# Mixture-of-experts blocks as pairs of one 128-row and one 64-row pass in a hybrid decoder step

### Which function is being tuned?

```python
gsel = argmax(h @ w_rg + b_rg)                     # 1 of 4 groups per token
top_i = top 2 of the 8 experts of that group       # weights: softmax of the two, times the group's
y[token] = sum over its 2 experts of
    weight * ((silu(h @ w_gate[e]) * (h @ w_up[e])) @ w_down[e])   # 1024x512, 1024x512, 512x1024
out = x + y
```

### What was edited?

The block table has two kinds of places. In each pair, p = 0 is a *heavy* place of up to 128 rows and p = 1 a *light* place of up to 64 rows. An expert with 1 to 64 assignments takes one light block, one with 65 to 128 takes one heavy block, and more take heavy blocks and a light one as the rest asks. The number of pairs is the larger of the number of heavy blocks and half of all blocks, rounded up; light blocks that are over go to heavy places. Places left empty still run, with the last expert's matrices.

In the heavy pass nothing changes. In the light pass the gate product goes to PSUM partitions 0 to 63 and the up product to 64 to 127, step by step in turn; the same holds for the two halves of down. Copies, gathers and stores of the light pass have 64 rows. `y_scr` grows from 48 to 64 blocks of 128 rows, so `stage_mix` has 16 fills in place of 12.

```diff
-MAXB = 50
+MAXH = 32
+COLS = 2 * MAXH + 1
+LIGHT = 64
...
-    m.y_scr = nc.dram_tensor("y_scratch", [(MAXB - 2) * P, D], F32, kind="Internal").ap()
+    m.y_scr = nc.dram_tensor("y_scratch", [2 * MAXH * P, D], F32, kind="Internal").ap()
```

TensorE, the light pass of `stage_experts`:

```diff
+                    b = i * 2 + 1
+                    pe.wait_ge(g_landed[1], i * 16 + 16)
+                    pe.wait_ge(u_landed[1], i * 16 + 16)
+                    pe.wait_ge(S["xT_ready"], b * 2 + 2)
+                    pe.wait_ge(S["silu_done"], b + 1)
+                    for k in range(KD):
+                        for side, bank, w, sem in ((low, g_ps, wg[1], "gate_done"), (high, u_ps, wu[1], "up_done")):
+                            mm = nc.tensor.matmul(bank[side, :], xT[:, 1, k, 0:LIGHT], w[:, k, :],
+                                                  start=(k == 0), stop=(k == KD - 1))
...
+                    turn_x(0, 0)
+                    pe.wait_ge(S["hid_ready"], b + 1)
+                    turn_hid()
+                    turn_x(0, 1)
...
+                    for k in range(4):
+                        for half, side in enumerate((low, high)):
+                            mm = nc.tensor.matmul(y_ps[side, half, :], hidT[:, 1, k, 0:LIGHT],
+                                                  wd[1][:, k, 512 * half:512 * (half + 1)],
+                                                  start=(k == 0), stop=(k == 3))
```

VectorE and ScalarE in the same stage (r is 128 or 64):

```diff
+                nc.vector.memset(x[high, 1, :], 0.0).then_inc(S["x_padded"], 1)
...
-                        nc.vector.tensor_tensor(hid, u_ps, gated, ALU.mult).then_inc(S["hid_ready"], 1)
+                        nc.vector.tensor_tensor(hid[0:r], u_ps[side], gated[side], ALU.mult).then_inc(S["hid_ready"], 1)
...
-                        nc.vector.tensor_copy(hidT[:, p], h_ps).then_inc(S["hidT_ready"], 1)
+                        nc.vector.tensor_copy(hidT[:, p, :, 0:r], h_ps[:, :, 0:r]).then_inc(S["hidT_ready"], 1)
...
+                            nc.scalar.activation(gated[high], g_ps[low], ACT.Silu).then_inc(S["silu_done"], 1)
```

`stage_route`: `upto_mask` and its two GpSimd instructions go. The end positions come from five shifted additions, the owners of the places from a small matrix product, and the rows from a longer chain (cut to its shape; 11 instructions of 32 elements stand at the last "..."):

```diff
-                step(nc.vector.tensor_tensor(ends_by, upto_mask, bcast(blocks.unsqueeze(1), [P, NE, NE]), ALU.mult))
-                step(nc.vector.tensor_reduce(ends, ends_by, AX.X, ALU.add))
-
-                step(nc.vector.tensor_tensor(owner_by, bcast(count_f[:, 0:MAXB].unsqueeze(2), [P, MAXB, NE]),
-                                             bcast(ends.unsqueeze(1), [P, MAXB, NE]), ALU.is_ge))
-                step(nc.vector.tensor_reduce(owner, owner_by, AX.X, ALU.add))
...
+                step(nc.vector.tensor_tensor(over.rearrange("p e j w -> p e (j w)"), bcast(cnt.unsqueeze(2), [P, NE, 18]),
+                                             bcast(by64[:, 0:18].unsqueeze(1), [P, NE, 18]), ALU.is_gt))
...
+                for i in range(5):
+                    src, dst = sums[i % 2], sums[1 - i % 2]
+                    step(nc.vector.tensor_tensor(dst[:, :, 16:16 + NE], src[:, :, 16:16 + NE],
+                                                 src[:, :, 16 - 2 ** i:16 + NE - 2 ** i], ALU.add))
...
+                dve.wait_ge(S["owners_counted"], 1)
+                step(nc.vector.tensor_copy(owner, owners))
...
+                step(nc.vector.tensor_tensor(small, row, bcast(limit.unsqueeze(1), [P, T, NE]), ALU.is_gt))
+                step(nc.vector.tensor_tensor(small, small, bcast(jump.unsqueeze(1), [P, T, NE]), ALU.mult))
+                step(nc.vector.tensor_tensor(row, row, small, ALU.add))
+                step(nc.vector.tensor_tensor(row, row, bcast(first_heavy.unsqueeze(1), [P, T, NE]), ALU.add))
```

More of the change, by code:

```diff
@@ L2091, in stage_route @@
         e2, s2, pg = (sb(x, [P, T]) for x in ("e2", "s2", "pg"))
-        blocks, ends, start = (sb(x, [P, NE]) for x in ("blocks", "ends", "start"))
         before = sb("before", [P, T + 1, NE])
-        over = sb("over", [P, NE, 9])
-        ends_by = sb("ends_by", [P, NE, NE])
+        over = sb("over", [P, NE, 9, 2])
+        blocks = sb("blocks", [P, 2, NE])
+        sums = [sb(f"sums{i}", [P, 2, 16 + NE]) for i in range(2)]
+        ends = sums[1][:, :, 16:16 + NE]
+        first = sb("first", [P, 2, NE])
+        limit, jump, early = (sb(x, [P, NE]) for x in ("limit", "jump", "early"))
+        shifted_ends = sb("shifted_ends", [P, 3, NE])
+        on_expert = sb("on_expert", [P, 3, NE])
+        end_of = sb("end_of", [P, 3])
+        begun = sb("begun", [NE, 3, MAXH])
         row = sb("row", [P, T, NE])
+        small = sb("small", [P, T, NE])
         dest = sb("dest", [P, 2, T])
[L2098 to L2101, removed]
+        owner = sb("owner", [P, 3, MAXH])
+        pairs_by = sb("pairs_by", [P, MAXH])
+        total, pairs, shift = (sb(x, [P, 1]) for x in ("total", "pairs", "shift"))
         dest_i = sb("dest_i", [P, 2 * T], I32)
@@ L2128, in _ @@
                 step(nc.gpsimd.memset(valid, 1.0))
[L2129 to L2133, removed]
+                nc.gpsimd.affine_select(out=valid[:, NT:T], in_=valid[:, NT:T], compare_op=ALU.is_ge, fill=0.0,
+                                        base=NB - 1, pattern=[[0, 1]], channel_multiplier=-1).then_inc(S["consts"], 1)
             @block.scalar
@@ L2149, in _ @@
                                  start=True, stop=True).then_inc(S["ranked"], 1)
+                pe.wait_ge(S["begun_ready"], 1)
+                nc.tensor.matmul(owners.rearrange("p w c -> p (w c)"), m.ones[0:NE, :], begun.rearrange("p w c -> p (w c)"),
+                                 start=True, stop=True).then_inc(S["owners_counted"], 1)
                 pe.wait_ge(S["one_hots_ready"], 1)
@@ new lines, in _ @@
+                step(nc.vector.tensor_copy(m.n_pairs, pairs))
+                step(nc.vector.tensor_tensor(first, ends, blocks, ALU.subtract))
+                dve.wait_ge(S["owners_counted"], 1)
+                step(nc.vector.tensor_copy(owner, owners))
+                of_light, of_heavy, of_late = owner[:, 0], owner[:, 1], owner[:, 2]
+                step(nc.vector.tensor_scalar(pairs_by, of_heavy, float(NE), None, ALU.is_equal))
+                step(nc.vector.tensor_tensor(of_late, of_late, of_heavy, ALU.subtract))
@@ L2286, in _ @@
                 sp.wait_ge(x_landed[1], 16)
-                first, second = (nc.values_load(m.block_expert[0:1, p:p + 1], engines=(CE.SP,), min_val=0,
-                                                max_val=NE - 1) for p in range(2))
-                load_expert(sp, m, 2, first, 0)
+                heavy, light = expert_of(0, 0), expert_of(0, 1)
+                load_expert(sp, m, 2, heavy, 0)
                 for w in range(3):
-                    load_expert(sp, m, w, second, 1)
+                    load_expert(sp, m, w, light, 1)
                 with sp.Fori(1, n) as i:
@@ new lines, in _ @@
+                    mm.then_inc(S["up_done"], 1)
+                    pe.wait_ge(x_landed[1], i * 16 + 16)
+                    turn_x(1, 0)
+                    pe.wait_ge(S["hid_ready"], b + 1)
+                    turn_hid()
+                    turn_x(1, 1)
+                    pe.wait_ge(S["hidT_ready"], b + 1)
+                    pe.wait_ge(d_landed[0], i * 16 + 16)
+                    pe.wait_ge(S["y_copied"], b * 2 + 1)
+                    for half in range(2):
+                        for k in range(4):
+                            mm = nc.tensor.matmul(y_ps[:, half, :], hidT[:, 0, k, :],
+                                                  wd[0][:, k, 512 * half:512 * (half + 1)],
+                                                  start=(k == 0), stop=(k == 3))
+                        mm.then_inc(S["down_done"], 1)
```

164 lines of the change are left out of this document (103 added, 61 removed).

### What does the profiler show before the change?

How to read it: one execution, slowest core, us unless ns; L and a number is a source line. 1 busy time by engine, 2 the same in 40 slices (tenths; PEclk the granted TensorE clock), 3 DMA queues, 4 the chain that set the end, 5 groups by cost and what they waited for, 6 DMA issues and landing times. The chain is left out here.

```text
span 3423.4 us, 34603 instructions
## 1 busy us (share of the span) xinstructions
PE 3093.3 (90%) x13590; PEld 2128.8 (62%) x13590; DVE 980.4 (29%) x1843; ACT 579.4 (17%) x1310; POOL 535.2 (16%) x544
## 2 busy tenths in 40 slices
PE   7999999994699999999999889999995999999993
PEld 4556776772477777787787778888553444444441
DVE  3222222224333443443444332221123101111113
ACT  2111111110022222222222231111000111011110
POOL 3212112222222221231222110000000000000002
PEclk9999999996699999999999779999996999999997
DMA  5002002006010110110000155610215988888874
GB/s 205 7 10 87 22 16 69 29 28 220 22 25 1 26 26 1 26 26 22 5 26 26 55 179 173 207 32 21 103 50 204 359 313 311 320 312 313 318 288 167
DMA packets 155413, 398.13 MB, mean 116 GB/s; under 512 B 10587, under 2 KB 93787, under 8 KB 142943
## 3 DMA queue, kind: packets, MB, share of 16 engines
q1 hardware_dynamic: 143406, 353.19, 29.4%
q0 software_dynamic: 7264, 26.28, 2.1%
q10 hardware_dynamic: 4608, 16.78, 1.2%
HBM read 327.47 MB, written 68.95 MB: 116 GB/s over the span
## 5 line engine op out<-in xcount | busy, mean ns | idle before, releaser
L438 PE MATMUL at_p<-ring,hT 128*128 128x512 f32 x1152 | 531.9, 610 | 1.6 <-PEq L2476 1.6
L996 PE MATMUL dn_p<-hT,ring 128*128 128x344 f32 x1536 | 481.0, 459 | 5.0 <-DVE dn_rs L1320 5.0
L438 PEld LDWEIGHTS at_p<-ring,hT 128*128 128x128 f32 x1152 | 304.3, 273 | 161.0 <-issue 80.6
L996 PEld LDWEIGHTS dn_p<-hT,ring 128*128 128x128 f32 x1536 | 282.1, 193 | 127.2 <-DVE dn_rs L1320 6.5
L2365 PE MATMUL ex_y_ps<-ring,ex_hidT 128*128 128x512 f32 x512 | 228.1, 598 | 13.1 <-DVE ex_hidT L2390 13.1
L1764 PE MATMUL mx_prod<-hT,ring 128*128 128x256 f32 (+1 forms) x1024 | 234.9, 383 | 2.9 <-PEq L2476 2.9
L2346 PE MATMUL ex_ps_g<-ring,ex_xT 128*128 128x512 f32 x512 | 226.7, 596 | 0.9 <-DVE ex_xT L2377 0.9
L2350 PE MATMUL ex_ps_u<-ring,ex_xT 128*128 128x512 f32 x512 | 224.9, 592 | 0.0
L1764 PEld LDWEIGHTS mx_prod<-hT,ring 128*128 128x128 f32 x1024 | 195.6, 191 | 31.6 <-issue 3.1
L2387 DVE TENSOR_TENSOR ex_hid<-ex_ps_u,ex_gated 128x512 f32<-128x512 f32 x32 | 22.1, 692 | 650.6 <-PE ex_ps_u L2350 650.6
L2346 PEld LDWEIGHTS ex_ps_g<-ring,ex_xT 128*128 128x128 f32 x512 | 97.9, 191 | 124.2 <-issue 124.2
(11 more groups left out here) (375 smaller groups left out, 4000.1 us busy)
## 6 DMA issues: line engine op xcount, KB each, us to landing
ring<-in_w_e_gate SPq DMA_DIRECT2D x32, 2048.0 KB, 8.7
ring<-in_w_e_up SPq DMA_DIRECT2D x32, 2048.0 KB, 7.9
ring<-in_w_e_down SPq DMA_DIRECT2D x32, 2048.0 KB, 9.2
ring<-in_w_in SPq DMA_DIRECT2D x13, 2048.0 KB, 14.1
y_scratch<-tails SPq DMA_DIRECT2D x12, 2048.0 KB, 8.5
ring<-in_w_in SPq DMA_DIRECT2D x32, 512.0 KB, 6.6
y_scratch<-ex_y ACTq DMA_DIRECT2D x32, 512.0 KB, 8.9
ring<-in_cache_swa_kv SPq DMA_DIRECT2D x6, 2048.0 KB, 13.8
```

Of the source, the lines that this page charges most:

```text
L438: mm = nc.tensor.matmul(bank, perm_tokens(m.hT, g, t, k), weights[:, k, :], start=(k == 0), stop=(k == KD - 1))
L996: mm = nc.tensor.matmul(bankp[j][:, 0:C3], weights[:, k, WPOS[part], :], m.hT[:, k, j * C3:(j + 1) * C3], start=(k == 0), stop=(k == KD - 1))
```

### How fast was the old version?

| | |
|---|---|
| median of 3 runs | 3436.6 us (3434.82 to 3437.76) |
| the profiled execution's own time | 3425.55 us |
| its span from first to last instruction | 3423.4 us |
| mean granted TensorE clock | 0.944 |
| TensorE busy | 3093.3 us, 90% of the span |
| VectorE / ScalarE / GpSimd busy | 980.4 / 579.4 / 535.2 us |
| moved by DMA | 398.13 MB, mean 116 GB/s |

### Faster or slower?

New time over old: 0.958, so faster.

The changed kernel took 3290.7 us (median of 4 runs, 3285.6 to 3294.8) beside 3437.2 for the kernel before (median of 4), a ratio of 0.958 (95% interval 0.956 to 0.960). A second comparison of the same kernel, 5 runs beside 9, gave 3287.3 and 0.956 (0.954 to 0.958). The forecast was 3281.5, with bounds of its own from 3271 to 3292 and a range that reached up to 3312.

A forecast was written before the change was run, and what follows sets the result against it. TensorE was taken to bound the experts, DMA engines next. Sixteen pairs save 158 us and routing adds 2.8, so -155: 3270.5 from the profiled execution, 3281.5 with 11 us carried along; own bounds 3271 to 3292, range reaching 3312.

The forecast's parts named there:

- The overlap: Light pass: two 64-column products at two column positions take the time of one; 9.87 us saved per pass, 158 in all.
- The loads: Expert stage: 14.2 MB per 36.8 us pair needs 385 GB/s; the DMA engines keep up and TensorE never waits.
- the tenth that I read from 46 us at 425 GB/s: Start of expert stage: loads in line moved 425 GB/s for 46 us, covering the needed 385 with a tenth to spare.
- The routing: Routing chain before the first gather: replaced instructions lengthen the path by 2.8 us, bounds +1 and +5.
- The fills: stage_mix: four more DMAs of 2 MB are hidden by TensorE's own work and counted as nothing.
- The pairs: Expert loop: 16 heavy and 16 light blocks make 16 pairs as before; rival of a 17th pair +37 us, chance 0.02.
- I count nothing, bounds -1 and +1: Last light pass: result copies come together (+0.6 us), its half-length store saves about as much; net zero.
- my sum: Whole kernel: -158 us for sixteen pairs and +2.8 for the routing chain make -155.
- I carried 11 us along as an offset: Whole kernel: profiled execution, 3425.55 us, lay 11 under the 3436.6 median; added to 3270.5 to forecast 3281.5.
- Wide positions don't overlap: Rival, light passes: 64-column products run one after another, nothing saved, new waits and routing added: 3447 us; chance 0.04.
- The clock falls: Rival, light passes: closer short waits drop TensorE to 1.2 GHz and the gain is gone, near 3440 us; chance 0.02.
- that division gave 370 GB/s: Rival, expert loads: 315 / 0.85 as the DMA ceiling makes loads the bound, 3296 us, far end 3313; chance 0.14.

The follow-up runs named there:

- extra_load: Changed kernel with one more 2 MB DMA in each of 15 pairs, the light expert's down matrix again, into memory nothing reads: 3309.8 us.
- same_position: Changed kernel with both products of each light pair at the same column position, same interleaved order and waits: 3445.2 us.
- the moved wait: GpSimd starts an even tile's gathers only once both tiles ahead are added; combine 58.9 us on the kernel before, 60.2 on the changed kernel.
- the deep buffers: Changed kernel with nine pairs of row buffers in combine in place of two: 3273.3 us; with six result buffers in place of two as well: 3270.4 us.

### Why was the prediction right, point by point?

- **The overlap.** Right, in mechanism and almost in size. A light pass was to save 9.87 us; a pair takes 37.0 us in place of 46.6, so it saves 9.6, and sixteen of them 153 in place of 158. Silu and `hid` made the way to down 2.87 where 2.93 was worked out. Two things made up the 0.3: I read one block of the pair, p = 0 at 23.34 us, and the other, which the light pass replaced, is 0.09 shorter; and going into and out of the column positions costs 0.09 to 0.16 in four places of a pair (down before a light pass 7.06, gate behind it 6.97, the light products 7.02 and 3.59), 0.5 in all where I had counted 0.20.
- **The loads.** Right: 385 GB/s against 385, no wait of TensorE for `ring` in the steady part. The room was smaller than the tenth that I read from 46 us at 425 GB/s: *extra_load* sustained 410 to 415. The rule in the Trainium skill (DMA: Bandwidth & Descriptors, "Where 436 GB/s comes from") that about 358 GB/s bind between HBM and SBUF is not borne out by this trace, with 385 GB/s over 480 us. I had read it too widely: right above that section the same page of the Trainium skill gives 358 as what each core gets with both cores streaming. This kernel runs on one core.
- **The routing.** +2.8 forecast, +2.8 and +3.1 measured (51.8 us in both traces before, 54.6 and 54.9 after).
- **The fills.** From the first fill to the load of w_o it took 331.8 us with 12 (2075.65 to 2407.42) and 331.6 with 16 (2079.53 to 2411.16): no cost.
- **The pairs.** 256 heavy gate and 256 light gate records: 16 and 16.
- **What I missed.** The step "I count nothing, bounds -1 and +1" for the end. I looked at the last pass and not at what follows it: combine took 6 to 12 us longer in the two pairs of traces. In my sum with the measured terms, -153 for the pairs, +2.8, 1 for a longer first gate product (8.7 us at a mean granted clock of 0.81 before, 9.1 and 10.1 at 0.78 and 0.70 after) and +6 for combine make -143, which is what the second pair of traces shows from the first iota on. The two comparisons of medians give -147 and -150. The 4 to 7 us between are not explained: what combine took in the runs without a trace is not known, and both traced executions of the old kernel were faster than its median.
- **Where luck helped.** From the profiled execution's own time I had 3270.5, and the profiled execution after took 3294.8, 24 us more: 12 of them in combine, 7 in the experts, 5 ahead of the routing. The forecast is only 9 us under the median because I carried 11 us along as an offset that I did not explain; by the second trace of the old kernel, more of it was combine, short in that one execution, than drift ahead of the routing. The measured 3290.7 lies 1 us inside my own bounds of 3271 to 3292.
- **The rivals.** "Wide positions don't overlap" was realised as *same_position* and cost what it should. "The clock falls" did not come: 1.00 in the steady part, with TensorE idle 0.83 us before each light pass's transposes.

Left open: whether the change itself brings combine into step. Six traces without the moved wait and the deep buffers speak for it (49.1 and 54.4 us with the old code; 61.3, 60.4, 56.8 and 56.4 with the new). How combine starts speaks against it. The moved wait acts only from the third tile on, so nine traces can be compared in how long VectorE waits for the second tile once the first is added: 0.68, 0.72 and 0 us with the old code, 0.17, 0, 0.22, 0.60, 0.75 and 0.50 with the new. Both codes start close to in step in some executions and staggered in others. *same_position* and *extra_load* run staggered at first (10.4 and 10.7 us for two tiles) and slide into step. No run isolates what decides it.

### What carries over to other kernels?

When a block fills only half of the array's columns, look whether two products with the same rows as weights can stand side by side, interleaved record by record. Here it halved their time (7.02 us in place of 13.88) with float32 and 64 columns, and the price was small and known from the rows, mainly the step (silu) that used to run beside the second product. Work out the loads' rate for the shorter pass before trusting the gain, and from a stretch where loads stand in line, not by dividing a rate by the DMA share; that division gave 370 GB/s, the short stretch 425, and 410 to 415 could be sustained. Look also at what follows the stage that you change: a loop with only two buffers between a gather and its use took 49 to 61 us from one execution to another, and more buffers made it 17 to 20 us shorter, more than any of the small terms of this sum.

### What did the runs show that I had not expected?

- The same combine code takes 49 to 61 us with two tiles in flight, in part by its rhythm: 9.5 to 12.5 us for two tiles when staggered, 12.1 to 14.2 in step. GpSimd's issue of an indirect gather takes about 0.94 us, and 1.7 to 2.0 us when an addition of VectorE (128x1024, 1.28 us) has started 0.1 to 0.4 us before it.
- A DMA share of 0.97 at 385 GB/s is not the end: with 9% more bytes the same stage ran at 414 GB/s and a share of 1.01. With loads standing in line one load took 26 to 34 us to land (medians) instead of 11 to 14, and TensorE lost nothing in the second to fourth pair and 2.1 to 2.6 us in each from the sixth on.
- Changing between full and half-width products cost 0.09 to 0.16 us each time, seen as a longer first step (0.48 in place of 0.43 us) or a later first record.
